# First RG-LRU stage of a two-layer hybrid trunk on eight cores: x products as a node of their own, weight slots in another order, the second x ahead of the output projection's slots, those slots fetched per tile

**Trace summary.** The page is one execution under the profiler, slowest core; times in us unless marked ns, Lnnn a source line. Parts: engine busy times, 40 slices in busy tenths (PEclk is TensorE's granted clock), DMA queues, the critical chain, the costliest instruction groups (busy, mean ns, idle before and its releaser), DMA issues.

```text
span 1549.9 us, 23717 instructions; the slowest of 8 cores (1537.9 to 1549.9 us)
## 1 busy us (share of the span) xinstructions
PE 1471.6 (95%) x9480; PEld 928.5 (60%) x9480; DVE 759.6 (49%) x1322; ACT 769.7 (50%) x1279; POOL 156.7 (10%) x300
## 2 busy tenths in 40 slices
PE   5587899999899999999999999999999999999996
PEld 2344566666566666666666656666666666666664
DVE  4676421376578632632137667872462226664213
ACT  3887312434679854631244578885551133453122
POOL 1001110101011100111010101100101100011100
PEclk9788999999999999999999999999999999999998
DMA  9666696446966675959372779654869826485901
GB/s 173 116 97 102 106 170 113 71 80 109 185 108 124 101 142 116 191 80 172 59 122 57 141 140 155 116 97 98 173 138 145 142 45 119 76 147 83 175 8 76
DMA packets 47630, 180.88 MB, mean 117 GB/s; under 512 B 5280, under 2 KB 5280, under 8 KB 47008
## 3 DMA queue, kind: packets, MB, share of 16 engines
q0 software_dynamic: 42624, 155.21, 60.2%
q1 hardware_dynamic: 4896, 24.16, 4.6%
HBM read 325.39 MB, written 9.14 MB: 216 GB/s over the span
## 4 chain that ended last, share of the span: by engine, by line
PE 85%; DMA 7%; DVE 3%; ACT 3%; issue 1%; POOL 0%; SPq 0%; POOLq 0%; DVEq 0%
PE PS L516 85%; DMA WR<-wts 6%; DVE AR L472 2%; ACT AR L472 2%; DVE HNT L472 1%; ACT L472 1%; ACT SQ L472 1%; DMA X<-xin 0%; POOL WR L477 0%; DVE G L472 0%; DVE X L472 0%; DVE Y L472 0%; ACT RSTD L472 0%; ACT Y L472 0%; SPq L477 0%
## 5 line engine op out<-in xcount | busy, mean ns | idle before, releaser
L516 PE MATMUL PS<-HNT,WR 128*128 128x355 bf16 (+4 forms) x6144 | 965.0, 317 | 28.1 <-DMA WR<-wts 22.4
L516 PEld LDWEIGHTS PS<-HNT,WR 128*128 128x128 bf16 x6144 | 603.5, 98 | 378.3 <-DMA WR<-wts 27.9
L516 PE MATMUL PS<-AR,WR 128*128 128x355 bf16 (+1 forms) x2304 | 360.6, 315 | 18.8 <-ACT AR L472 18.8
L516 PEld LDWEIGHTS PS<-AR,WR 128*128 128x128 bf16 x2304 | 223.4, 97 | 147.8 <-ACT AR L472 20.1
L477 POOL DMA_DIRECT2D WR<-wts x296 | 156.5, 533 | 1312.7 <-PE PS L516 1298.3
L472 DVE TENSOR_TENSOR AR<-SIL,PS 128x355 bf16<-128x355 f32 (+1 forms) x264 | 135.3, 523 | 313.8 <-PE PS L516 289.5
L472 ACT ACTIVATE SIL<-PS 128x355 f32<-128x355 f32 (+1 forms) x264 | 120.4, 466 | 316.9 <-PE PS L516 308.6
L472 ACT ACTIVATE Y<-PS,PST 128x355 f32<-128x355 f32 (+1 forms) x192 | 106.8, 556 | 256.4 <-PE PS L516 256.4
L472 ACT ACT_TABLE_LOAD x122 | 156.5, 1283 | 3.2 <-PEq L398 1.1
L472 DVE TENSOR_TENSOR Y<-Y,RSTD 128x1420 f32<-128x1420 f32 (+2 forms) x50 | 78.5, 1574 | 101.2 <-ACT RSTD L472 101.2
L472 DVE TENSOR_TENSOR SQ<-SQ 128x710 bf16<-128x710 bf16 (+3 forms) x72 | 33.8, 469 | 187.5 <-ACT SQ L472 186.6
(11 more groups left out here) (46 smaller groups left out, 434.1 us busy)
## 6 DMA issues: line engine op xcount, KB each, us to landing
WR<-wts POOLq DMA_DIRECT2D x296, 512.0 KB, 9.5
yout<-X SPq DMA_DIRECT2D x10, 710.0 KB, 10.4
Y<-xin SPq DMA_DIRECT2D x8, 710.0 KB, 10.9
HNT<-xin SPq DMA_DIRECT2D x4, 1420.0 KB, 11.8
X<-xin SPq DMA_DIRECT2D x4, 355.0 KB, 5.2
X<-xin SPq DMA_DIRECT2D x2, 710.0 KB, 13.4
yout<-X SPq DMA_DIRECT2D x4, 355.0 KB, 2.3
PST<-pst SPq DMA_DIRECT2D x1, 460.0 KB, 7.8
```

What stands on the lines that cost most here:

```text
L516: return e.matmul(out(), now(lhsT), now(rhs), start=a, stop=z)
```

**Timings so far.**

| what | value |
|---|---|
| measured time, median of 3 | 1549.9 us (1549.56 to 1550.56) |
| time of the profiled execution | 1551.47 us |
| span of its slowest core | 1549.9 us (all cores: 1537.9 to 1549.9) |
| mean granted TensorE clock, slowest core | 0.981 |
| TensorE busy | 1471.6 us, 95% |
| VectorE busy | 759.6 us, 49% |
| ScalarE busy | 769.7 us, 50% |
| DMA | 180.88 MB, mean 117 GB/s |

**Task.**

```python
def _rglru_block(x, conv_buf, h0, w_in, conv_w, conv_b, ga_w, ga_b, gx_w, gx_b, lam, w_out):
    z = x @ w_in                                   # (B, T, 2*D_RNN)
    gate, xr = z[..., :D_RNN], z[..., D_RNN:]
    xc, new_buf = _causal_dwconv(conv_buf, xr, conv_w)      # width 4
    xc = xc + conv_b
    hs, hT = _rglru(xc, h0, ga_w, ga_b, gx_w, gx_b, lam)    # block-diagonal gates, scan over T
    y = (hs * jax.nn.gelu(gate)) @ w_out
    return y, new_buf, hT

for i in range(DEPTH):                             # DEPTH = 2
    hn = _rmsnorm(x, norm_mix_pre[i])
    m = _rglru_block(hn, ...) if i == 0 else _shortconv_block(hn, ...)
    x = x + _rmsnorm(m, norm_mix_post[i])
    f = _swiglu(_rmsnorm(x, norm_ffn_pre[i]), ffn_w_gate[i], ffn_w_up[i], ffn_w_down[i])
    x = x + _rmsnorm(f, norm_ffn_post[i])
```

**Modification.** In the first group only: the four products of the first unit were one node, interleaved over the contraction; now the two x products are one node, and the two gate products one node each. The first weight fetch waited for all four quarters of tile 0's x; now for the second quarter alone. The ten first slots come in another order. The load of tile 1's x waited for slot 3, fifth in line; now again for slot 3, which is sixth in line. The first output projection slot waits for tile 1's x, and the output projection's four slots are fetched twice, once per tile, with four FFN slots between. The pre-norm of tile 1 is created after block 1, not block 0. The convolution and the bf16 copy of its result are marked urgent in the rank. In all groups: every stage draws offsets of 0 to 12 from a seed of its own and adds them to the `prio` of a unit's nodes (before, all were 0), and `SKEW`, the lag in units of tile 1 behind tile 0 in the short convolution stage, goes from 8 to 7. `PRE_HALF` and `STRONG` are 0 and do nothing. Cut to what acts:

```diff
@@ constants
-X_GATE = 3
-SKEW = 8
+JA = 4
+X_GATE = 5
+O_GATE = 1
+W_GATED = 1
+SKEW = 7
 PRE_FOLD = 0
+PRE_HALF = 0
+STRONG = 0
+XCB_URGENT = 1
+CONV_URGENT = 1
...
-PN1 = 0
+PN1 = 1
...
-R_FIRST = [0, 1, 8, 2, 3, 4, 5, 9, 6, 7]
+R_FIRST = [0, 1, 8, 2, 4, 3, 9, 6, 5, 7]
...
-SEED = 1
-SPREAD = 0
+SEEDS = (5674, 0, 66879, 58223, 55177, 31453, 73573, 91806, 63942, 23177, 18211, 40162, 75721, 54175, 84685, 95062)
+SPREAD = 12
@@ class Plan
-        self.rnd = SEED
-        self.off = 0
+        self.strong = 0
+        self.rnd, self.on, self.off = 0, False, 0
+
+    def stage(self, i):
+        self.rnd, self.on = SEEDS[i], SEEDS[i] > 0
 
     def shift(self):
 
         self.rnd = (self.rnd * 1103515245 + 12345) % 2147483648
-        self.off = (self.rnd >> 8) % (SPREAD + 1)
+        self.off = (self.rnd >> 8) % (SPREAD + 1) if self.on else 0
...
-                    return (load, not n.urgent, all(b.pool.name != "PS" for b in n.bufs), n.prio)
+                    return (-n.strong, load, not n.urgent, all(b.pool.name != "PS" for b in n.bufs), n.prio)
@@ fetch_all and the load of the second x
-            fetch(0, R_FIRST, (0, XK(0)))
+            fetch(0, R_FIRST, (0, XK(0)[W_GATED:W_GATED + 1]))
+            load_x(0, 1, [slots[(0, R_FIRST[X_GATE])][0]()])
+            fetch(0, range(W_RGO, W_FF0), (0, XK(1)) if O_GATE else None)
+            fetch(0, range(W_FF0, W_FF0 + JA))
             fetch(0, range(W_RGO, W_FF0))
-            fetch(0, range(W_FF0, W_FF0 + JF))
+            fetch(0, range(W_FF0 + JA, W_FF0 + JF))
...
         fetch_all()
-        load_x(0, 1, [slots[(0, X_GATE)][0]()])
@@ mixer_out
-                wv, key = wslot(g, base + m // 2, KC, 256)
+                wv, key = wslot(g, base + m // 2, KC, 256, n if g == 0 and base == W_RGO else -1)
@@ rg_block
             if unit == 0:
-                MM(front, after=cells(F["XC"], 4) + cells(F["GG"], 4), turn=True)
-            else:
-                for i, grp in enumerate(front):
+                MM(front[:2], after=cells(F["XC"], 4), turn=True)
+            for i, grp in enumerate(front):
+                if unit or i > 1:
                     MM([grp], after=cf("XC" if i < 2 else "GG", F, i % 2))
+            P.urgent = g < CONV_URGENT
             for j in range(2):
...
+            P.urgent = g < XCB_URGENT
             if GP_X and g == 0:
...
             else:
                 ACTF(XCB[:, :, 0:sz], XC[:, :, 0:sz], AF.Copy, 2 * sz, cells(F["XC"], 4), cells(F["XCB"], 2))
+            P.urgent = False
@@ main program
+        P.stage(0)
...
         for g in range(NGRP):
+            P.stage(1 + 5 * g)
...
+            P.stage(2 + 5 * g)
             ffn_down(g, 0, W_DN0)
+            P.stage(3 + 5 * g)
...
+            P.stage(4 + 5 * g)
...
+            P.stage(5 + 5 * g)
             ffn_down(g, 1, W_DN1)
```

More of the change, by code:

```diff
@@ L165 @@
 TABLE_US = 1.28
-TABLE_HOLD = 4.0
-SEED = 1
-SPREAD = 0
+TABLE_HOLD = 4
+SEEDS = (5674, 0, 66879, 58223, 55177, 31453, 73573, 91806, 63942, 23177, 18211, 40162, 75721, 54175, 84685, 95062)
+SPREAD = 12
 F_SILU, F_GELU, F_TANH, F_EXP, F_LN = {18}, {11}, {0, 11, 18}, {0, 6}, {6}
@@ L241, in add @@
         n.urgent = self.urgent
+        n.strong = self.strong
         reads = dict.fromkeys(k for p in parts for k in p[1])
@@ L623, in pre_norm @@
                 ACTF(lambda c=c: SQ[:, q.i + c // 4, c % 4:c % 4 + w, 0:sz], lambda c=c: xv(c, w), AF.Square, w * sz, xk(c, w), [q(i / 2) for i in range(c // 2, (c + w) // 2)])
-            if PRE_FOLD > (g == 0 and mixer and layer == 0):
+            if PRE_HALF and (g or not mixer or layer):
+                fold(q, 0, 2, 2, sz)
+                fold(q, 0, 1, 1, sz)
+                R, rk = norm_rstd(q, sz, (0, 4, 5, 6, 7))
+            elif PRE_FOLD > (g == 0 and mixer and layer == 0):
                 fold(q, 0, 4, 4, sz)
@@ L742, in rg_block @@
                     COPY(OST[:, c, O_RGC_S:O_RGC_S + 48].rearrange("p (s t) -> p s t", t=3), XRS[:, :, 4:7], sk, [("OST", c)])
+            P.urgent = g < XCB_URGENT
             if GP_X and g == 0:
                 OP("pool", "tensor_scalar", XCB[:, :, 0:sz], XC[:, :, 0:sz], 1.0, 0.0, reads=cells(F["XC"], 4), writes=cells(F["XCB"], 2),
-                   us=0.1 + 0.8e-3 * 2 * sz, op0=ALU.mult, op1=ALU.add)
+                   us=0.1 + 1.3e-3 * 2 * sz, op0=ALU.mult, op1=ALU.add)
             else:
                 ACTF(XCB[:, :, 0:sz], XC[:, :, 0:sz], AF.Copy, 2 * sz, cells(F["XC"], 4), cells(F["XCB"], 2))
+            P.urgent = False
             ACTF(GG[:, :, 0:sz], lambda: PS[:, bg.i:bg.i + 2, 0:sz], AF.Gelu_apprx_tanh, 2 * sz, [bg(0), bg(1)], cells(F["GG"], 4))
@@ L862, in build @@
         unit = 0
+        P.stage(0)
         for n in range(NTILE):
             for blk in range(4):
+                P.strong = STRONG if n == 0 else 0
                 rg_block(0, n, blk, unit)
+                P.strong = 0
                 unit += 1
                 if n == 0 and blk == PN1:
+                    P.strong = STRONG
                     pre_norm(0, 1, R_NORM, 0, True, calm=True)
+                    P.strong = 0
+            P.strong = STRONG if n == 0 else 0
             mixer_out(0, n, W_RGO, R_NORM + 2)
             pre_norm(0, n, R_NORM + 4, 0, False)
+            P.strong = 0
         P.bias = 100000
```

**Forecast.** In the first 200 us the prediction saw not TensorE but its waits for weight slots and ScalarE's gate activations as the bound. Sum: 1549.9 - 9 + 2 - 1 = 1541.9 us; predicted 1542 us, range 1532 to 1551.

**Outcome.** Faster: a run takes 0.62% less time than it did.

The changed kernel took 1541.1 and 1541.4 us, against 1549.8 us (median of 4) for the kernel before: ratio 0.9938, 95% interval 0.9921 to 0.9954. The profiled execution took 1541.4 us; its cores' spans are 1532.5 to 1539.5 us, median 1534.9, against 1537.9 to 1549.9, median 1543.1, before: 8.2 us less in the median core.

The account below looks back on a forecast made before the run.

Parts of the forecast that it names:

- 9 us of gain in the first stage: First 200 us: earlier first convolution and earlier TensorE restart overlap, feeding the same chain; taken together as 9 us of gain.
- 2 us of cost for the refetched slots: Tile 0's output projection: four slots fetched twice, 11 us of transfer, mostly in idle DMA time; charged 2 us.
- 1 us of gain in the other stages: All other stages: reordering by seeds moves little, as TensorE is 98 to 99% busy there; 1 us of gain.
- the start of a chain that VectorE and ScalarE then carry: First unit: earlier gate and separate x products take 6 to 7 us off the start of the chain.
- the 18 to 19 us: First unit: estimated start of the first convolution, before at 25.49 us, as it needs one slot less.
- the new order of the slots: TensorE's restart at 46.14 us, after a 4.9 us weight wait: earlier, since x slots come first; no separate size.
- 3.5 us for opening the fetch at the second quarter of x: First weight fetch: issued at 9.91 us before; the second quarter landed at 5.97 us, so about 3.5 us earlier.
- 11 us as the way to a slower kernel: First FFN pass: repeated slots delay its weights by their full 11 us, eating the head's gain; 1553 us, slower 0.11.
- idle DMA time: First tile's projection: its released slots fill idle DMA time, so only 2 us of 11 us transfer is charged.

**Why the time was right and the reason was not.**

**What was right: direction and size.** The forecast was 1542 us, from 9 us of gain in the first stage, 2 us of cost for the refetched slots and 1 us of gain in the other stages. Measured were 1541.1 and 1541.4 us, and 8.2 us of gain in the median core. That the sum came out so near was luck: its main term was argued from an early start that by itself is worth little, and the two small terms, neither of which any run showed, nearly cancel.

**The main cause is the order of the work in the engines' lists, not the earlier start.** The forecast said that 6 to 7 us come off the start of a chain that VectorE and ScalarE then carry. The start did come, and near the 18 to 19 us that the forecast gave it: the first convolution began at 19.4 instead of 26.3 us (median core). But with every list of the kernel before kept and only the x products written ahead of the gate products, so that the convolution started 5.4 us earlier, the ratio was 1.0018 (0.9986 to 1.0051), no gain. With the same split of the node in the kernel before and the plan made anew, which adds to that start nothing but another order of the engines' lists, it was 0.9937 (0.9920 to 0.9955), as much as the whole change gives. So a list scheduler turned a small edit of one node into another order of work, and in the kernel before that order is worth all of the 0.6%. The step that failed is the carrying of the start along the chain.

**In the changed kernel the start and the gate together are about half of the gain.** Its lists were kept while one part at a time was taken back. The x and gate products interleaved again put the convolution off by 6.4 us and cost 0.1% (0.9948 against 0.9938). The weight fetch behind all of x cost 0.2% (0.9960). Both intervals overlap with that of the changed kernel. So about half of its 0.6% is neither of the two, and the order is the main candidate for it: with the late gate, the plan made anew gives 0.9991 where the lists kept give 0.9960. No run took it apart further: the new order of the slots, the output projection's slots behind the second x, the later creation of tile 1's pre-norm, the urgent convolution and the offsets of the first stage changed the plan together, and none was run alone.

**Where the start goes.** Weight slots bound the first stage until about 47 us. With the lists of before kept and the early start, TensorE still restarted at 47.3 us against 47.5 us, behind a wait for a slot that grew from 4.9 to 5.8 us (medians over the cores). The earlier work only waits longer. In the changed kernel the restart came at 44.1 us, 3.4 us earlier, which the forecast put down to the new order of the slots; but with its weight fetch behind all of x and the lists kept it came at 48.3 us, so in that order the early gate carries it. The changed kernel also shows the lost start from the other side: with the products interleaved again and the lists kept, the wait shrank. Core 6, first the changed kernel with its first convolution at 20.46 us, then the same lists with the first convolution at 25.43 us:

```profile
45.52 6.56 PE L527 MATMUL PS<-HNT,WR 128*128 128x355 bf16 x24 [7.12 <-DMA WR<-wts]
44.09 5.50 PE L532 MATMUL PS<-HNT,WR 128*128 128x355 bf16 x24 [2.67 <-DMA WR<-wts]
```

**What the better order does, by the trace.** Between 60 and 140 us the stage is carried by VectorE and ScalarE: of each 40 us they are busy 30 to 36. The order of TensorE's list is read here as what leaves them without work; that reading is argued from the traces. Before, the 64 products of tile 0's output projection stand ahead of the next block of tile 1, and VectorE, whose list goes on with that projection's squares, waits. Kernel before, slowest core, timeline (58 of the 64 products, and VectorE's wait of 6.14 us):

```profile
88.70 11.96 PE L516 MATMUL PS<-G,WR 128*128 128x355 bf16 x58 [0.98 <-DVE G L472]
...
98.12 0.53 DVE L472 TENSOR_TENSOR SQ<-SQ 128x710 bf16<-128x710 bf16 x1 [6.14 <-ACT SQ L472]
```

With the split alone and the plan made anew, a block of tile 1 (x products, 358 columns) stands ahead of the projection, and VectorE has that block's convolution to do meanwhile. Its slowest core, timeline:

```profile
90.48 4.20 PE L516 MATMUL PS<-HNT,WR 128*128 128x358 bf16 x16
...
94.51 9.96 PE L516 MATMUL PS<-G,WR 128*128 128x355 bf16 x64
95.64 0.64 DVE L472 TENSOR_SCALAR AR<-PS,PST 128x355 f32<-128x355 f32 x1
...
100.90 0.53 DVE L472 TENSOR_TENSOR SQ<-SQ 128x710 bf16<-128x710 bf16 x1
```

The changed kernel puts eight x products into the middle of the projection (slowest core, timeline):

```profile
88.42 2.93 PE L527 MATMUL PS<-G,WR 128*128 128x355 bf16 x10 [2.00 <-DVE G L483]
91.14 1.86 PE L527 MATMUL PS<-HNT,WR 128*128 128x358 bf16 x8
92.84 7.51 PE L527 MATMUL PS<-G,WR 128*128 128x355 bf16 x48
```

VectorE's busy time between 60 and 100 us (median core) follows: 29.9 us before, 33.5 in the changed kernel, 33.4 with the split alone planned anew, and 29.7 with the same split and the lists kept. Four kernels have 29 to 31 us and ratios of 0.9987 and above: the kernel before, the same with the early gate, the same with the early start and its lists kept, and the change with the late gate planned anew. The others have 33 us or more and ratios of 0.9960 and below. The tie is loose. The highest busy time, 35.3 us, belongs to the changed kernel with the late gate and its lists kept, at 0.9960; in the changed kernel with the node joined and its lists kept, two cores with 30.1 and 30.4 us reach tile 1's projection at 134.4 and 135.9 us, among the cores with 33 us or more (133.2 to 136.6 us); and up to 140 us VectorE is busy for nearly the same time before and after (95.3 and 96.4 us), so its work is done earlier, not more of it. No run moved that one block alone, so what share of the gain it is stays open.

**The early gate: a real part, with little of it at the first product.** The forecast gave 3.5 us for opening the fetch at the second quarter of x; it opened 3.0 us earlier (7.2 against 10.2 us, median core). The first product came only 1.1 us earlier (14.9 against 16.0 us). Most of that is in the late cores: before, the first product came at 15.1 to 15.5 us in four cores and at 18.1 to 18.3 us in three, and in the changed kernel it comes at 14.6 to 15.8 us in all eight. The weights now travel together with the rest of x. The Trainium skill, page "Trainium Kernel Development and Optimization", section "Key Constraints", says that transfers issued from different queues run on the same 16 DMA engines and interleave; the trace agrees, as x's last quarter was used at 10.00 us instead of 9.33 in the slowest cores. In the kernel before, with the lists kept, the early gate alone gave 0.13% (ratio 0.9987, 0.9976 to 0.9997, about 2 us). Taken back in the changed kernel with the lists kept, it cost 0.2% (0.9960 against 0.9938, intervals overlap).

**The refetched slots** were charged 2 us, with 11 us as the way to a slower kernel. With the slots fetched once the time was the same (ratio 0.9935 against 0.9938), so they cost nothing that the runs can tell. The second fetch of the projection's slots is issued between 91.9 and 100.9 us in the slowest core; the DMA share is 0.69 between 80 and 100 us and full (1.04) between 100 and 120 us. So it isn't idle DMA time alone that they fill, as the forecast had it, yet TensorE's waits for weight slots up to 200 us are 18.6 us with the second fetch and 18.4 us without it (medians).

**The offsets in the other stages** were given 1 us and brought nothing: with all of them and SKEW taken back the ratio was 0.9936.

**The parts do not add up, and need not.** The split alone planned anew gives all; the change with the late gate planned anew gives almost nothing (0.9991), though it holds the split, while the same late gate with the lists kept gives 0.9960. Between those two only the order differs, by 0.3%.

**A part of the order's gain lies far behind the first stage.** Between 850 and 960 us the kernels that run the lists of before (the kernel itself, the early gate alone, the early start alone) still wait for weight slots, 0.8, 1.8 and 1.4 us in the median and up to 4.0 us in one core. The eight kernels with lists planned otherwise wait not at all there, but for 0.8 us in two cores of one of them. Core 3 of the kernel before, TensorE's waits between 850 and 960 us (the changed kernel's same core has no such line):

```profile
PE PS L516 <- DMA WR<-wts: 3.2, 3, 2.0
```

It goes with this that the change with the late gate planned anew, 14 products behind the kernel before at 200 us and at 800 us, is nearly level with it at 1000 us (1.5 behind) and at the end. Why these waits go away is open.

**What to carry to other kernels.**

Where a program lays out the instruction lists by a model, any edit is two edits: the wait or work that was meant, and a new order of everything behind it. Separate them by making the edit once before the plan and once only when the lists are written; here the same split gave 0.9937 in the first way and 1.0018 in the second. A start that is earlier counts only up to the next wait for something that did not move; look first for the wait that ends last in the stage and for the engine that carries what comes behind it.

**What the runs showed of the hardware.**

In these traces TensorE's busy time is no measure of progress where the granted clock changes. On the slowest cores, up to 140 us, the changed kernel was busy for 98.95 us with 495 products, and the split alone for 90.19 us with 488: 0.200 against 0.185 us a product. The windows show it (stretch, length, PE busy and count, and further on the granted clock, 0.84 and 0.89); first the changed kernel:

```profile
0.00:140.00 140.00, 98.95 (x495) 51.07 (x496) 96.32 (x161) 97.53 (x145) 17.26 (x36) 0.84 0.80 137
```

and the kernel before with the split alone, planned anew:

```profile
0.00:140.00 140.00, 90.19 (x488) 50.40 (x489) 96.31 (x161) 101.52 (x148) 15.12 (x32) 0.89 0.71 122
```

Within the changed kernel the same shows: 64 products after a wait of 3.1 us, from 123.69 us on, took 13.50 us at a granted clock of 0.78, and the 64 that followed at full clock, from 137.02 us on, took 9.97 us. That the change pays for its shorter waits at the clock isn't shown: its slowest core had 0.84 up to 140 us where the slowest core of the kernel before had 0.87, but the median core had 0.87 in both.

The Trainium skill, page "Trainium Kernel Development and Optimization", section "Best Practices", advises judging the distance to the roofline by MFU and by how busy the weight loads are, not by the matmuls' busy share. The trace agrees for these two cores, since the weight loads' busy time (51.07 and 50.40 us) follows the count of products and the matmuls' does not. It holds less where the clock is lower still: on core 0 of the kernel before with its x products written first, at a granted clock of 0.78 up to 140 us, the weight loads took 50.39 us for 453 products, 0.111 us a product against 0.103 in these two.
